# Layer 1's attention of a two-layer encoder as one stream over eight heads, with one ring of four PSUM banks

**Profile.** The page is one execution under the profiler, slowest core; times in us unless marked ns, Lnnn a source line. Parts: engine busy times, 40 slices in busy tenths (PEclk is TensorE's granted clock), DMA queues, the critical chain, the costliest instruction groups (busy, mean ns, idle before and its releaser), DMA issues.

```text
span 4548.3 us, 84426 instructions; the slowest of 8 cores (4497.0 to 4548.3 us)
## 1 busy us (share of the span) xinstructions
PE 4189.8 (92%) x29905; PEld 2297.2 (51%) x30224; DVE 1845.5 (41%) x3239; ACT 2017.2 (44%) x3826; POOL 213.0 (5%) x406
## 2 busy tenths in 40 slices
PE   6999999988989898999979999999889899989998
PEld 3454444445666665444444544444456666644443
DVE  3553412235655455223235534122356555452122
ACT  3698311114566667212216983111145655761111
POOL 0000000010000000000000000000100000000000
PEclk9999999999998899899989999999989999999999
DMA  5000345430010000448450003444300100004464
GB/s 123 12 9 16 52 70 79 69 59 14 11 18 11 11 15 10 94 76 162 83 138 12 9 16 52 70 79 69 62 11 11 18 13 10 14 15 78 76 112 88
DMA packets 81188, 221.13 MB, mean 49 GB/s; under 512 B 9192, under 2 KB 12008, under 8 KB 80272
## 3 DMA queue, kind: packets, MB, share of 16 engines
q0 software_dynamic: 57024, 169.27, 23.9%
q1 hardware_dynamic: 23760, 46.43, 3.4%
HBM read 368.14 MB, written 16.78 MB: 85 GB/s over the span
## 4 chain that ended last, share of the span: by engine, by line
PE 85%; DVE 7%; issue 3%; ACT 2%; DMA 1%; SPq 1%; DVEq 0%; POOL 0%; ACTq 0%; POOLq 0%
PE ps L763 27%; PE ps L787 13%; PE ps L880 9%; PE ps L699 5%; PE ps L708 4%; PE ps L804 4%; PE ps L832 3%; PE ps L830 3%; PE ps L738 2%; PE ps L813 2%; PE ps L905 2%; PE ps L542 1%; PE ps L648 1%; PE ps L561 1%; PE ps L576 1%
## 5 line engine op out<-in xcount | busy, mean ns | idle before, releaser
L763 PE MATMUL ps<-sb 128*128 128x512 bf16 x5518 | 1239.6, 384 | 6.2
L1090 ACT ACTIVATE sb<-ps 128x512 bf16<-128x512 f32 x1760 | 904.9, 632 | 512.0 <-PE ps L840 238.9
L763 PEld LDWEIGHTS ps<-sb 128*128 128x128 bf16 x5632 | 556.4, 99 | 680.7 <-issue 74.9
L880 PE MATMUL ps<-sb 128*128 128x129 bf16 x7040 | 711.5, 225 | 4.4 <-ACT sb L1090 1.2
L880 PEld LDWEIGHTS ps<-sb 128*128 128x128 bf16 x7040 | 553.0, 101 | 194.0 <-issue 49.7
L787 PE MATMUL ps<-sb 128*128 128x512 bf16 x2759 | 625.2, 379 | 5.1 <-DMA sb<-wflat 2.1
L1034 ACT ACTIVATE sb<-ps 128x512 f32<-128x512 f32 x352 | 210.1, 597 | 941.2 <-PE ps L763 938.4
L1304 DVE TENSOR_TENSOR sb<-sb,ps 128x512 bf16<-128x512 f32 x352 | 241.9, 687 | 929.7 <-PE ps L763 895.2
L1016 ACT ACTIVATE sb<-ps 128x512 bf16<-128x512 f32 x1024 | 511.0, 666 | 63.9 <-PE ps L699 61.8
L1287 DVE TENSOR_TENSOR sb<-sb,ps 128x512 f32<-128x512 f32 x448 | 291.9, 683 | 571.1 <-PE ps L787 499.0
L937 ACT ACTIVATE sb<-sb 128x512 bf16<-128x512 f32 x288 | 178.2, 628 | 708.3 <-DVE sb L1287 667.0
(11 more groups left out here) (101 smaller groups left out, 3463.1 us busy)
## 6 DMA issues: line engine op xcount, KB each, us to landing
sb<-wflat POOLq DMA_DIRECT2D x212, 512.0 KB, 6.2
sb<-wflat POOLq DMA_DIRECT2D x128, 352.0 KB, 5.5
sb<-xT SPq DMA_DIRECT2D x96, 256.0 KB, 10.1
outT<-sb SPq DMA_DIRECT2D x64, 256.0 KB, 5.1
sb<-wflat POOLq DMA_DIRECT2D x26, 256.0 KB, 5.0
sb<-cflat SPq DMA_DIRECT2D x4, 1024.0 KB, 13.4
sb<-wflat POOLq DMA_DIRECT2D x18, 128.0 KB, 3.0
sb<-cflat POOLq DMA_DIRECT2D x2, 640.0 KB, 14.5
```

Of the source, the lines that this page charges most:

```text
L763: ins = pe.e.matmul(k.PS(b), w[:, which * 1024 + kc * 128: which * 1024 + (kc + 1) * 128], k.HNap(kc, tc * 512, (tc + 1) * 512), start=kc ...
L880: ins = pe.e.matmul(k.PS(ab, lo, lo + 129), pa[:, qb * 128:(qb + 1) * 128], k.vh[h % 2][:, j * 129:(j + 1) * 129], start=first and qb in ( ...
L1090: act.e.activation(out=k.pt1[:, i * 512:(i + 1) * 512], in_=k.PS(k.banks.of[key]), func=AF.Exp, scale=1.0).then_inc(k.p_ready.h, k.p_ready ...
```

**Old kernel.**

| | us |
|---|---|
| median of 3 runs (lowest to highest) | 4511.8 (4508.38 to 4981.54) |
| the profiled execution, its own time | 4549.85 |
| its span, slowest core (all cores) | 4548.3 (4497.0 to 4548.3) |
| busy: TensorE | 4189.8 (92%) |
| busy: ScalarE | 2017.2 (44%) |
| busy: VectorE | 1845.5 (41%) |
| granted TensorE clock, mean of a core | 0.951 to 0.967 |

**Computes.**

```python
# B=16, S=2048, D=1024; layer 1: H=8 heads, 2 maps of d=64, value dim 128
def diff_attention(q, k, v, lam, slopes):
    ...
        dist = jnp.abs(qpos[:, None] - kpos[None, :]).astype(jnp.float32)
        bias = -slopes[:, None, None] * dist[None]
        s = jnp.einsum('bqhmd,bkhmd->mbhqk', qblk, k).astype(jnp.float32) * scale + bias[None, None]
        p = jax.nn.softmax(s, axis=-1)
        a = (p[0] - lam * p[1]).astype(v.dtype)
        return jnp.einsum('bhqk,bkhe->bqhe', a, v)
    ...
def diff_block(hn, w_qkv, ..., subln_g, w_out, lam_init, slopes):
    qkv = hn @ w_qkv                       # D -> q, k, v of all heads
    ...
    o = diff_attention(q, k, v, lam, slopes)
    o = rmsnorm(o, subln_g) * (1.0 - lam_init)
    return o.reshape(B, S, DIFF_WIDTH) @ w_out
    ...
    for layer in range(DEPTH):             # DEPTH = 2
        hn = rmsnorm(h, attn_norm_g[layer])
        ...                                # mix: hybrid_pool_mla or diff_block
        h = h + mix
        h = h + swiglu(rmsnorm(h, ffn_norm_g[layer]), ...)
    return rmsnorm(h, final_norm_g)
```

**Patch.**

- The tiles of all eight heads of layer 1 form one list; `attn1_order` yields the scores and products of this stream and gives the side work (projections of the next head, transposes, output projections of heads 0 to 3) its places in it, at least three tiles apart.
- Score tiles and side work take their banks in turn from one ring of four (0, 1, 2, 7), where three were the scores' and one the side work's.
- The transposes of a chunk come 8 tiles after its `rest`, which comes 12 tiles after its last product; only the last chunk's lies behind the stream.
- The output projection of heads 4 to 7 is one pass of four products per bank behind the stream, with the squares of the next norm; it was two passes of two.
- Weight slots are taken from a list of free slots in the order in which they are given back, and the first two weights of layer 1 are loaded ahead of the position and mask constants, behind which they stood.
- The f1 norm has buffers of its own for squares and factors; the transposed outputs have four heads' room.

```diff
+RLAG = 12
+TLAG = 8
+SPACING = 3
+def attn1_order():
+    flat = []
+    first = []
+    for h in range(8):
+        first.append(len(flat))
+        flat += [(h, x, tile) for x, tile in enumerate(attn_tiles(2, keep_alibi(h)))]
+    n = len(flat)
+    first.append(n)
+    due = []
+    for h in range(7):
+        m = first[h + 1] - first[h]
+        due.append((first[h], "ext", h + 1))
+        due += [(first[h] + 2 + u * (m - 8) // 12, "proj", (h + 1, u)) for u in range(12)]
+    for g2 in range(2):
+        a, b = first[2 * g2 + 2], first[2 * g2 + 4]
+        due += [(a + 24 + i * (b - a - 40) // 32, "out", (g2, i)) for i in range(32)]
+    due.sort(key=lambda d: d[0])
+    rest = []
+    trs = []
+    last = -SPACING
+    for t in range(n + DEPTH):
+        if t < n:
+            h, x, tile = flat[t]
+            if x == 0 and h > 0:
+                while any(d[1] == "proj" and d[2][0] == h for d in due):
+                    yield due[0][1:]
+                    due.pop(0)
+            yield "scores", flat[t]
+        if t >= DEPTH:
+            h, x, tile = flat[t - DEPTH]
+            yield "pv", flat[t - DEPTH]
+            c, j, m, head, final = tile
+            if final:
+                yield "end", (h, c, m)
+                if m == 1:
+                    rest.append((t + RLAG, (h, c)))
+        if rest and rest[0][0] <= t:
+            hc = rest.pop(0)[1]
+            yield "rest", hc
+            trs.append((t + TLAG, hc))
+        if due and due[0][1] == "ext" and due[0][0] <= t:
+            yield due.pop(0)[1:]
+        if t - last >= SPACING:
+            if trs and trs[0][0] <= t:
+                yield "tr", trs.pop(0)[1]
+                last = t
+            elif due and due[0][0] <= t:
+                yield due.pop(0)[1:]
+                last = t
+    while due:
+        yield due.pop(0)[1:]
+    while trs:
+        yield "tr", trs.pop(0)[1]
...
-    k.banks.groups.update({"s": [0, 1, 2], "acc0": [3, 4], "acc1": [5, 6], "side": [7]})
+    k.banks.groups.update({"s": [0, 1, 2, 7], "acc0": [3, 4], "acc1": [5, 6]})
...
+    for what, x in attn1_order():          # pe_attn1; scores and pv as before
...
+        elif what == "proj":
+            h, u = x
+            if u == 0:
+                w, wkey = W.next(pe, ("wqk", h))
+                wv, wvkey = W.next(pe, ("wvv", h))
+            pe_proj1(pe, k, s, h, u, w, wv, "s")
+            if u == 11:
+                W.close(wkey)
+                W.close(wvkey)
+        elif what == "tr":
+            pe_transpose(pe, k, s, 1, x[0], x[1], k.ost1, "s")
+        elif what == "out":
+            g2, i = x
+            if i == 0:
+                wo, wokey = W.next(pe, ("wo1h", g2))
+            pe_out1(pe, k, s, g2, i // NCH, i % NCH, [wo], "s")
+            if i == 31:
+                W.close(wokey)
+    w2, wkey2 = W.next(pe, ("wo1h", 2))
+    w3, wkey3 = W.next(pe, ("wo1h", 3))
+    for i in range(4 * NCH):
+        tc, n = divmod(i, NCH)
+        if i == 2 * NCH:
+            pe_transpose(pe, k, s, 1, 7, 3, k.ost1, "g")
+        pe_out1(pe, k, s, 2, tc, n, [w2, w3], "g")
+        if i >= OLAG:
+            pe_sum(pe, k, s, "f1", (i - OLAG) // NCH, (i - OLAG) % NCH, (i - OLAG) % 4)
...
+    for what, x in attn1_order():          # dve_attn1, in the same order
+        if what == "end":
+            dve_end1(dve, k, s, x[0], x[1], x[2])
+        elif what == "ext":
+            dve_ext1(dve, k, s, x)
+        elif what == "proj":
+            dve_proj1(dve, k, s, x[0], x[1])
+        elif what == "rest":
+            dve_rest1(dve, k, s, x[0], x[1])
+        elif what == "tr":
+            dve_tr1(dve, k, s, x[0], x[1])
+        elif what == "out":
+            g2, i = x
+            dve_residual(dve, k, s, O1[g2], "d0" if g2 == 0 else O1[g2 - 1], i % NCH, i // NCH)
+    for i in range(4 * NCH):
+        if i == 4:
+            dve_rest1(dve, k, s, 7, 3)
+        if i == 2 * NCH:
+            dve_tr1(dve, k, s, 7, 3)
+        dve_residual(dve, k, s, "o1", O1[1], i % NCH, i // NCH)
+        if i >= HLAG:
+            dve_hn(dve, k, s, "f1", (i - HLAG) // NCH, (i - HLAG) % NCH)
...
-    for i, key in enumerate(k.worder):     # pool_program
+    for i, (key, slot, former) in enumerate(k.worder):
...
-        if key == ("wqk", 0):
-            pool_layer1(pool, k, s_l1)
-            s_l1 += 1
-        slot = i % NSLOT
         off, F = k.wcat[key]
-        if i >= NSLOT:
-            pool.wait_ge(k.bank_full, ("w", i - NSLOT))
+        if former is not None:
+            pool.wait_ge(k.bank_full, former)
         pool.e.dma_start(out=k.wring[...], in_=k.wflat[:, off:off + F], ...)
+        if key == ("wvv", 0):
+            pool_layer1(pool, k, s_l1)
+            s_l1 += 1
```

More of the change, by code:

```diff
@@ L283, with attn_order @@
 DEPTH = 3
-DEFER = 12
-def attn_order(tiles, nunits, has_rest):
+def attn_order(tiles, nunits):
     n = len(tiles)
@@ L312, in attn_order @@
         unit += 1
-    while rest:
-        yield "rest", rest.pop(0)[1]
+RLAG = 12
[54 more added lines that the diff above has]
+        yield "tr", trs.pop(0)[1]
+    assert [r[1] for r in rest] == [(7, 3)]
 def keep_all(c, j):
@@ L468, in cst, with rstd_of, sq_of @@
         return self.cpers[:, off:off + n]
-    def rstd_of(self, tc):
-        return self.rstd[:, (tc % 2) * 512:(tc % 2 + 1) * 512]
+    def rstd_of(self, name, tc):
+        r = self.rstd_f1 if name == "f1" else self.rstd
+        return r[:, (tc % 2) * 512:(tc % 2 + 1) * 512]
+    def sq_of(self, name, slot):
+        sq = self.sq_f1 if name == "f1" else self.sq
+        return sq[:, slot * 512:(slot + 1) * 512]
     def rstdx_of(self, tc):
@@ L488 @@
 AFTER_FFN = ["a1", "fin"]
-O1 = ["o1p0", "o1p1", "o1p2", "o1"]
+O1 = ["o1p0", "o1p1", "o1"]
 OLAG = 3
@@ L522, in __init__ @@
         self.k = k
-        self.used = 0
+        self.free = [(i, None) for i in range(NSLOT)]
+        self.slot_of = {}
     def next(self, pe, key):
         k = self.k
-        i = self.used
-        self.used += 1
-        k.worder.append(key)
-        slot = i % NSLOT
+        i = len(k.worder)
+        slot, former = self.free.pop(0)
+        k.worder.append((key, slot, former))
+        self.slot_of[i] = slot
         off, F = k.wcat[key]
@@ L533, in next, with close @@
         return k.wring[:, slot * SLOT: slot * SLOT + F], ("w", i)
+    def close(self, wkey):
+        self.k.bank_full.also(wkey)
+        self.free.append((self.slot_of[wkey[1]], wkey))
 def pe_sum(pe, k, s, name, tc, kc, slot):
@@ L541, in pe_sum @@
     pe.wait_ge(k.sq_ready, (s, name, tc, kc))
-    pe.e.matmul(k.PS(k.banks.of[key]), k.ones, k.sq[:, slot * 512:(slot + 1) * 512], start=kc == 0, stop=kc == NCH - 1).then_inc(
+    pe.e.matmul(k.PS(k.banks.of[key]), k.ones, k.sq_of(name, slot), start=kc == 0, stop=kc == NCH - 1).then_inc(
         k.sq_used.h, k.sq_used.mark((s, name, tc, kc)))
@@ L660, in pe_k0, with pe_transpose @@
     ins.then_inc(k.bank_full.h, k.bank_full.mark(key))
[L663 to L676, removed]
+def pe_transpose(pe, k, s, layer, h, tc, ost, group):
+    key = (s, "tr", layer, h, tc)
+    b = bank(pe, k, group, key, k.dve_out)
+    if layer == 0:
+        pe.wait_ge(k.dve_out, (s, "acc0", h, tc))
+    else:
+        pe.wait_ge(k.o_ready, (s, layer, h, tc))
+    pbf = k.PS(b).bitcast(BF16)
+    for t4 in range(4):
+        tb = tc * 4 + t4
+        ins = pe.e.transpose(pbf[:, t4 * 128:(t4 + 1) * 128], ost[:, tb * 128:(tb + 1) * 128], k.ident)
+    ins.then_inc(k.bank_full.h, k.bank_full.mark(key))
 def pe_attn0(pe, k, s, W):
@@ L691, in pe_attn0 @@
             wq, wqkey = W.next(pe, ("wq", h + 1))
-        for what, x in attn_order(tiles, 8 if nxt else 0, False):
+        for what, x in attn_order(tiles, 8 if nxt else 0):
             if what == "scores":
@@ L717, in pe_attn0 @@
                 if x == 7:
-                    k.bank_full.also(wqkey)
+                    W.close(wqkey)
         if h % 2 == 1:
-            pe_transpose(pe, k, s, 0, h, k.ost)
+            for tc in range(4):
+                pe_transpose(pe, k, s, 0, h, tc, k.ost, "g")
 def pe_out0(pe, k, s, W):
@@ L791, in pe_ffn, with pe_proj1 @@
                 ins.then_inc(k.bank_full.h, k.bank_full.mark(key))
-            k.bank_full.also(wkey0)
-            k.bank_full.also(wkey1)
-def pe_proj1(pe, k, s, h, u, w, wv, group="side"):
+            W.close(wkey0)
+            W.close(wkey1)
+def pe_proj1(pe, k, s, h, u, w, wv, group):
     tc, what = divmod(u, 3)
@@ L851, in pe_attn1 @@
             pe_sum(pe, k, s, "a1", 3, NCH - 1, 1)
-    k.bank_full.also(wkey)
-    k.bank_full.also(wvkey)
+    W.close(wkey)
+    W.close(wvkey)
     pe.wait_ge(k.k_in[5], (s, "cd"))
     slot = 0
[L856 to L894, removed]
@@ L897, in pe_out1 @@
[L897 to L911, removed]
+    for what, x in attn1_order():
+        if what == "scores":
+            h, i, tile = x
+            pe_scores1(pe, k, s, h, i, tile)
+            k.scores_full.now[(s, "lasttile", h)] = k.scores_full.n
```

(132 more changed lines are left out.)

44 lines of the change are left out of this document (19 added, 25 removed).

**After the run.** Run time went up by 1.7%.

The kernel after the change is slower: 4586 and 4589 us beside 4508 to 4512 us before; the ratio is 1.0171, with a 95% interval of 1.0141 to 1.0200. The profiled execution took 4588.58 us, its slowest core 4587.0 us.

The account below looks back on a forecast made before the run. The prediction took TensorE to bound layer 1's attention, with some 190 us of idle in reach. Its terms summed as 4511.8 - 205 + 45, or about 4350 us, between 4265 and 4430.

Parts of the forecast that it names:

- TensorE as the engine that sets the pace: Layer 1's attention: TensorE busy 719 of 815 us in the first sequence, about 96 us idle per sequence within reach.
- The transposes' wait: Layer 1, each head's end: the 107.1 us wait for the last normalised tile goes, minus 105 us.
- The weights' wait: Layer 1's first projection: the 30.6 us wait for weights shrinks as their loads go first, minus 20 us.
- The last output projection: Layer 1: twice the products per chunk fill gaps spent on squares and residuals, minus 20 us.
- the price of a blocked bank: Heads 0 to 5: side results behind VectorE's closing chain block the ring; 48 closings at 1 to 2 us more, plus 45.
- the clock: Layer 1's 16 head ends: stretches with a gap were granted 0.80, without one 1.00; minus 60 us as an estimate.
- the wait term: Heads 0 to 5 of layer 1: added TensorE waits for side results behind VectorE's closing chain, plus 45 us.
- The rival that was named: Both sequences: most of 350 side units wait 1 us for VectorE, about 4655 us; slower was given 0.04.

**Why the prediction was wrong.**

The main cause of the loss is that VectorE runs each chunk's closing chain of nine operations without a break, while the side results, which VectorE alone empties from PSUM, now come every three tiles. A side result that falls behind the chain holds its bank (in one case of the trace a projection's products ended at 1513.6 us and its bank was empty at 1519.3), and TensorE stands until VectorE comes. In the changed kernel this happened once behind each of the 24 closings of heads 0 to 5, for 4.0 us on average, 95 us in each sequence. The common ring makes it worse: the fourth use of the ring after the held bank is often a score, and not only the next side unit. Single edits show both. Layer 1's attention of the first sequence took, in us, with the span of the whole kernel in brackets, all on core 5:

| | closing chain unbroken | closing chain spread, one operation per tile |
|---|---|---|
| kernel before, side work in a bank of its own | 800.4 (4497.0) | 781.0 (4454.1) |
| kernel before, projections in the common ring | 860.6 (4619.9) | not run |
| stream, side work in a bank of its own | 813.7 (4487.5) | 713.8 (4291.5) |
| stream, common ring (the change as made: left) | 855.3 (4578.1) | 737.9 (4340.0) |

In the stream the unbroken chain costs 196 to 238 us and the ring 48 to 91 us of the whole time. Without the ring the change would have come out even with the kernel before; without the unbroken chain it would have gained what was forecast.

Point by point:

- TensorE as the engine that sets the pace, with some 96 us of idle per sequence: right. VectorE's rate is no limit either, at 453 us busy in 855; it is the order of its work that delays, not its amount.
- The transposes' wait would lose 105 us: right. In layer 1 the transposes waited 111 us for VectorE before and 6 us after.
- The weights' wait would shrink by 20 us in all: right in kind and too small. The stage's first projection waited 28 us for its weights before, in both sequences together, and not at all after.
- The last output projection would win 20 us: half of it came. The waits for squares in that stretch fell from 20.5 to 10.5 us in both sequences together; why the rest stayed was not tested.
- **The step that failed: the price of a blocked bank, put at 45 us in all.** The prediction saw the mechanism (a side result behind the chain of 0.69 us operations, the ring blocked four takes later) and reckoned with 48 closings in heads 0 to 5 at 1 to 2 us more than before. The count was exactly right: 48 gaps, 24 in each sequence. The price of one was not. Scores, side units and value products waited 244 us for VectorE instead of 48, some 196 us more, or 4.1 us per closing; and 45 us is below even the prediction's own 48 times 1 to 2 us, which is 48 to 96. The mean of 2.8 us that stood behind it was taken from ten waits of the kernel before. In the case just named the gap of 4.4 us is mostly the remaining chain, some 4.3 us from the end of the projection to VectorE's first copy of it, and 1.4 us of copies, less the 1.4 us that TensorE still had to do. The ring is not the whole of the difference: in the stream with the side work in a bank of its own, 20 gaps per sequence of 3.7 us on average remained.
- **The second step that failed: the clock, put at 60 us of gain.** It was reckoned that the lower clock came from the gaps at the 16 head ends and would go with them. These gaps went, but the new ones, one at each of the 48 closings, brought the lower clock back: the stage's granted clock is 0.92 after and 0.94 before, and the same products are busy for 30 us longer in both sequences together. Only when the chain was spread did the clock rise, to 0.98, and the busy time of the first sequence fall to 681 us, from 704 before the change and 720 after it. With the chain spread the same products were busy for 53 us less than before the change in both sequences together, so the size of 60 us was near what could be had, but its sign hung on the wait term; it was added as if it stood by itself. The rows that it was read from are of core 0, whose clock before was 0.81 from 1390 to 1465 us with TensorE busy for 74 of 75 us, so without a gap; on core 5 it was 1.00 there.

The terms then nearly close: 105 us from the transposes, 28 from the weights and 10 from the last projection are won, 196 are lost in waits and 30 to the clock, which leaves a loss of 83 us; 81 were measured between the spans of core 5.

The forecast of a gain from the stream was not idle: with the chain spread and the ring kept, the stream took 3.5% off the kernel before (4340.0 us instead of 4497.0), 3.6% being the forecast. There the two terms hold, with waits 48 us over those of the kernel before and 53 us won by the clock. But that is a kernel that the prediction did not describe. In the kernel before, the same spreading was worth 1.0%, in the stream 4.4 to 5.2%. So the stream and VectorE's order belong together. That the dense side work is what puts so many results behind a chain fits the gaps (24 per sequence, and none in the last two heads, where side units are rarer), but the distance between side units was not varied by itself.

The rival that was named, 350 side units at 1 us each, had the right sign, with a time of 4655 us beside 4586 to 4589 measured, but not the right form: 48 waits of 4 us and not most of 350 of 1 us. The chance of 0.04 that it was given was far too small, since the two terms that were wrong, the wait and the clock, both hung on the same blocked banks.

The Trainium skill says on the page "Perfetto Trace Analysis", section "Matmuls", that independent groups of matmuls should take turns in different PSUM banks so that one group's emptying overlaps the next group's products. Here more turns in common made it worse: with the ring alone, in the order of the kernel before, the span of core 5 rose from 4497.0 to 4619.9 us and the scores' waits for VectorE from 14 to 114 us, because a score, whose own bank ScalarE empties, now had to wait for banks that VectorE empties. The Trainium skill's page "TensorE: Matmul & The Clock Gate", section "Architectural detail: the array is 16× 32×32, not 1× 128×128", says that VectorE takes its instructions strictly in order. The trace after agrees: VectorE's first copy of the projection that was complete at about 1513.6 us began at 1517.94, 0.17 us after the last operation of the closing chain.

**What to carry to other kernels.**

Before side work is put among the products that set the pace, ask which engine empties it and what the longest unbroken run of other work on that engine is. Price one blocked result by what is left of that run and its own copies, less the work that the pacing engine still has (here 4.3 and 1.4 less 1.4 us), and not by the mean of the waits seen where side work is rare. Such a run can be cut without changing its amount: here one operation per tile, in place of the whole chain, took 5% off the time of the changed kernel. A bank of its own for the side work helps too, but by itself moves part of the wait to the next side unit. And let the clock term follow the sign of the wait term.

**What the runs showed of the hardware.**

In the changed kernel gaps of 2.7 to 6.6 us on TensorE, one after each closing, went with a granted clock under the full 2.4 GHz: on core 5 the stretches of 25 us between 1165 and 1640 us, where gaps follow each other every 21 to 33 us, were granted 0.86 to 0.97, as a mean over the two levels of 1.2 and 2.4 GHz. From 1640 to 1790 us, with no gap of over 2 us, every stretch was granted 1.00. Core 5 (us, busy time of TensorE, its weight loads, VectorE, ScalarE and GpSimd, clock, DMA share, GB/s):

```profile
1390.00:1415.00 25.00, 20.26 (x201) 14.56 (x200) 10.29 (x19) 15.39 (x31) 0.00 (x0) 0.86 0.01 1
1440.00:1465.00 25.00, 18.89 (x149) 12.23 (x147) 11.79 (x22) 13.19 (x26) 0.00 (x0) 0.86 0.01 2
...
1665.00:1690.00 25.00, 23.37 (x268) 17.16 (x266) 12.52 (x24) 19.32 (x41) 0.00 (x0) 1.00 0.01 2
```

With the chain spread, in three stretches in a row (the same time of the span, not the same place in the work):

```profile
1390.00:1415.00 25.00, 22.68 (x220) 15.68 (x218) 13.33 (x25) 15.96 (x32) 1.06 (x2) 0.93 0.04 4
1415.00:1440.00 25.00, 22.94 (x241) 16.22 (x240) 16.02 (x30) 18.44 (x37) 0.00 (x0) 1.00 0.16 32
1440.00:1465.00 25.00, 24.44 (x269) 17.47 (x267) 14.14 (x27) 17.14 (x35) 0.00 (x0) 1.00 0.01 2
```

The first of them was still granted 0.93, though its longest gap was 1.7 us; what lowered the clock there is not shown. The gaps of the changed kernel cost twice. Between the changed kernel and the one with the closing chain spread over the tiles, layer 1's attention of the first sequence shrank by 117 us, of which 78 were idle time (134.8 to 57.0) and 40 the slower products (720.5 to 680.9). The Trainium skill's page "TensorE: Matmul & The Clock Gate", section "Part 1: The HAM clock gate", describes a gate that halves the engine's clock when it is idle and lifts the limit when it is busy; these rows agree with it, with 0.86 and 1.00 in the changed kernel's rows with and without the gaps.
